# Attention with 64-row scores and pieces of the first merge product between its heads

## The chip, the cores and the metric

The kernel runs on 1 core of one Trainium2 chip. The metric is the device time of one execution in microseconds. The kernel before was timed three times: 2109.76, 2110.62 and 2114.48 us, median 2110.62. One further execution was profiled; it took 2112.3 us, and its span from the first instruction to the last is 2110.3 us.

## The reference

The reference is one inference step of a model of two layers on 384 tokens (128 of a prompt, 256 of a latent grid), each token 1024 wide, all in fp32. In each layer one input projection feeds three token mixers: a gated DeltaNet (GDN), a gated linear attention (GLA) and a differential attention of four heads. Each mixer's output (512 wide) goes through its own branch projection to 1024; the three are weighed by sigmoid gates (the merge logits, 3 x 1024 columns of the input projection) and added; an output projection, a residual and a layer norm follow, then a mixture of experts. Modulation vectors, linear in SiLU of a condition, shift, scale and gate these steps.

```python
# differential attention: q, k have two halves (s) of 64 per head
s = jnp.einsum('bqhsd,bkhsd->bshqk', qb, kf) * DIFF_DH ** -0.5
p = jax.nn.softmax(s, axis=-1)
w = p[:, 0] - lam * p[:, 1]
return jnp.einsum('bhqk,bkhe->bqhe', w, vf)
```

The prompt tokens attend to the prompt; the latent tokens attend to the latent tokens and to 128 cached keys.

## The kernel before

The whole step is one program, written out by hand as one instruction stream for each engine: TensorE (PE), VectorE (DVE), ScalarE (ACT), GpSimd (POOL) and SyncE (SP), which issues the loads of the weights. Semaphores tie them. No scheduler moves anything: the order in the code is the order on the engine. Tokens lie in three tiles of 128 (tile 0 the prompt, 1 and 2 the grid).

**Banks.** PSUM has eight banks. `take` gives TensorE the next one in rotation, after waiting until its last reader has freed it; `full` is the reader's wait for the data, `drained` a wait until a reader has freed a bank. Seven banks rotate (`turning`); the eighth collects modulation columns. In the GDN stage six rotate, and bank 6 (`FILL_BANK`) is kept for pieces of another product that are put between the steps there.

**Weights.** Weights come in blocks of 2 MB through a ring of three slots. `arrived` and `reserve` put a block at the end of the list `order`; SP loads the list in order, each block into the slot of the block three places earlier, once `reusable` says that it was used up.

**Modulation.** Blocks of the modulation weights are worked off in two ways. Some are turned by TensorE: `mod_rows` (L501) multiplies eight narrow pieces into four 32-column strips of one bank, ScalarE copies the bank to `mrow`, and `mod_columns` (L514) turns it into columns. Others are summed by VectorE (`mod_products`, L1782 and L1785); of these, `mod_sum_columns` (L534) or `gate_rows` (L542) makes columns or rows on TensorE.

**Attention** (twelve turns m: three tiles times four heads). On TensorE one turn holds, in this order: for a tile's first head the transposes of its queries (L858); the two scores of the head (L866); in the first three turns the transposes of keys (L846); at a tile's second head a block of modulation columns and one of rows; the transposes of the weights of head m - 2 (L879); the product of the weights of head m - 3 with the values (L889). The queries lie twice in a zeroed buffer, once with the rows of half 0 and once with those of half 1, so that each score is a product over all 128 rows. VectorE takes the maxima of the two scores (L2114, L2115), the weights of head m - 1 (L2124 to L2129) and copies the output of head m - 4 (L2137). ScalarE copies queries (L1599) and keys (L1585), does the exponentials (L1607) and copies the turned weights (L1619).

**Merge.** For each branch TensorE computes two halves of the merge logits (`tokens_product`, L463: 24 products of 128x512 over three tiles and eight pieces of the contraction), then the branch projection (L913). ScalarE takes the sigmoid of the logits, VectorE multiplies and adds. After the first half the attention's output is turned (`finish_branch`, L489). The output projection (L463 again) and the layer norm follow.

The functions that are touched, with the line numbers of the profile:

Of the kernel before, what the change touches and what calls it, by code (L numbers as in the profile page):

```python
# [118 lines left out]
def program(nc, a, consts, y_prompt, y_sample, new_gdn, new_gla, new_k, new_v):  # L119
# [5 lines left out]
    with ExitStack() as ctx:  # L125
# [223 lines left out]
        def dq_z(s, h):  # L349
            return u_att[:, s * W5 + h * P:s * W5 + (h + 1) * P]  # L350
# [98 lines left out]
        def _(pe):  # L449
# [116 lines left out]
            for l in range(DEPTH):  # L566
# [267 lines left out]
                mod_rows(*MOD_TURNED[l][0])  # L834
                def keys(t):
# [11 lines left out]
                    mm.then_inc(ready, 1)  # L847

                keys(0)
                for m in range(T * H + 3):  # L850
                    if m < T * H:
# [9 lines left out]
                        for s in range(2):  # L861
# [4 lines left out]
                            pe.matmul(ps[:, 0:hi - lo], dq_z(s, h), dk_all[:, h, :][:, lo:hi],  # L866
# [25 lines left out]
                mod_columns(*MOD_TURNED[l][3])  # L892


                for s in range(3):
                    for half in range(2):
                        slot = arrived(pe, ("merge", l, 2 * s + half))
                        i = first_sum + 2 + 2 * s + half
                        if i < (8 if l == 0 else 12):
                            reserve(("mod",) + MOD_SUMMED[i])  # L900
                        tokens_product(("mergel", 2 * s + half), l, lambda k: ring_in[slot][:, k, :])
                        chunk_end["merge", l, 2 * s + half] = (("mergel", 2 * s + half), l, T - 1)
                        if s == half == 0:
                            finish_branch(l, 2)
                        elif l == 0 and s * 2 + half < 5:
                            mod_sum_columns(i - 1)
# [10 lines left out]
                    chunk_end["branch", l, s] = ("branch", l, s, T - 1, 1)  # L917
                for k in range(KC):
# [266 lines left out]
        def _(pool):  # L1185
# [57 lines left out]
            for l in range(DEPTH):  # L1243
# [96 lines left out]
                pool.memset(u_att[:, 0:2 * W5], 0.0).then_inc(sem("dq_zeroed"), 1)  # L1340
# [58 lines left out]
        def _(act):  # L1399
# [57 lines left out]
            for l in range(DEPTH):  # L1457
# [128 lines left out]

                keys_in(0)
                for m in range(T * H + 2):
                    if m < T * H:
                        t, h = divmod(m, H)  # L1590
                        n = l * T * H + m
                        if h == 0:
                            ps, free = full(act, ("qt", l, t))
                            if t == 0:
                                act.wait_ge(sem("dq_zeroed"), l + 1)
                            else:
                                full(act, ("sc", l, m - 1, 1))
                            for s in range(2):
                                ins = act.activation(u_att[s * 64:s * 64 + 64, s * W5:(s + 1) * W5], ps[s * 64:s * 64 + 64, :], ACT.Copy)  # L1599
                            ins.then_inc(free, 1)  # L1600
# [10 lines left out]
                        if h == 1:  # L1611
                            mod_rows_in(*MOD_TURNED[l][t + 1])
                    if m > 1:
# [5 lines left out]
                        act.activation(dwt(n % 2)[:, 0:nk], ps[:, 0:nk], ACT.Copy).then_inc(free, 1)  # L1619
                branch_root(act, l, 2)  # L1620

                for s in range(3):
                    for half in range(2):
                        for t in range(T):
                            if s == half == 0 and t == T - 1:
                                branch_ot(act, l, 2)
                            ps, free = full(act, (("mergel", 2 * s + half), l, t))
                            if s == half == t == 0:
                                act.wait_ge(sem("kv_out"), 32 * (l + 1))
                            if s and half == 0 and t == 0:  # L1630
                                drained(act, ("branch", l, s - 1, T - 1, 1))
                            act.activation(mg[:, t, half * W5:(half + 1) * W5], ps[:, :], ACT.Sigmoid).then_inc(free, 1)  # L1632
                for k in range(KC):
# [52 lines left out]
        def _(dve):  # L1686
# [144 lines left out]
            for l in range(DEPTH):  # L1831
# [333 lines left out]
                if l == 0:  # L2165
                    mod_out(0, 1)
# [220 lines left out]
```

## Time and profile before

| what | us |
|---|---|
| median of three runs | 2110.62 |
| profiled execution, its own time | 2112.3 |
| its span | 2110.3 |
| attention, layer 0 (first modulation rows to first merge product) | 435.16 to 489.68 |
| attention, layer 1 | 1447.26 to 1499.77 |
| merge, layer 0 | from 489.68 |
| merge, layer 1 | from 1499.77 |

TensorE is busy for 1863.8 us, 88% of the span, VectorE 41%, ScalarE 20%, GpSimd 11%. The page's chain of the work that ended last is 65% TensorE, 15% DMA and 11% VectorE. Busy shares are means over stages with different limits, so the stages are looked at one by one. A product of TensorE in fp32 shows two records, so 24 products are 48 records. Records of pipelined products overlap: a record's duration is longer than what it adds to the time, and the chain of waits shows what it adds.

### The profile page before, as it was taken

The page shows a single profiled execution, that of the slowest core. Times are in us where ns is not written, and L with a number is a line of the kernel's source. Part 1 is how long each engine was busy: PE and PEld are TensorE (multiplying, and loading weights), DVE is VectorE, ACT ScalarE, POOL GpSimd, SP SyncE. Part 2 cuts the span into 40 slices and gives each one's busy share as a digit, 9 for nine tenths or more (in the row PEclk, how much of TensorE's full clock was granted, in tenths as well). Part 3 has the DMA queues.
Part 4 walks back from the last instruction along what each step waited for, and adds up shares of the span by engine and source line. Part 5 has one row for each costly group of instructions (what it writes and reads, how often), then busy time and mean ns, then how long its engine had stood idle before and what let it go on. Part 6 is the DMA issues. An engine that isn't in the chain of part 4 may idle for free.

```text
span 2110.3 us, 20964 instructions
## 1 busy us (share of the span) xinstructions
PE 1863.8 (88%) x7727; PEld 1001.1 (47%) x7727; DVE 874.5 (41%) x1865; ACT 425.4 (20%) x799; POOL 225.0 (11%) x239
## 2 busy tenths in 40 slices
PE   7999999989999958879599999998999995988983
PEld 3546766445444434225254666644544443424541
DVE  1537757737253340000563776674621134000006
ACT  1131152142000221111223213413300022111111
POOL 2233420000000000001002332100000000000000
PEclk9999999999999979999799999999999997999996
DMA  9631020454455369989822011126343236998393
GB/s 330 212 115 41 1 85 17 162 176 140 144 175 184 146 233 419 422 357 396 320 80 84 7 41 56 45 96 235 126 141 120 102 145 228 411 422 332 145 421 142
DMA packets 108572, 393.17 MB, mean 186 GB/s; under 512 B 6562, under 2 KB 6946, under 8 KB 83792
## 3 DMA queue, kind: packets, MB, share of 16 engines
q1 hardware_dynamic: 97456, 355.74, 44.6%
q0 software_dynamic: 11040, 36.43, 4.9%
q8 instruction: 47, 0.77, 0.1%
q14 instruction: 29, 0.24, 0.0%
HBM read 369.06 MB, written 23.08 MB: 186 GB/s over the span
## 4 chain that ended last, share of the span: by engine, by line
PE 65%; DMA 15%; DVE 11%; ACT 4%; issue 4%; SPq 1%; POOL 1%; DVEq 0%; POOLq 0%; ACTq 0%
PE bank L463 23%; DMA s_gla<-in_exp_w_up 9%; PE bank L1000 8%; PE bank L634 6%; PE bank L586 6%; PE bank L913 6%; PE bank L1021 3%; DMA ring<-in_exp_w_gate 2%; PE bank L650 2%; DMA qkvp<-token_rows,row_index 1%; DMA shared<-expert_rows 1%; DMA expert_rows<-shared,row_home 1%; PE bank L806 1%; PE bank L501 1%; PE bank L816 1%
## 5 line engine op out<-in xcount | busy, mean ns | idle before, releaser
L463 PE MATMUL bank<-ring,xt_gla 128*128 128x512 f32 x1248 | 541.3, 594 | 2.8 <-ACT xt_gla L1635 1.9
L463 PEld LDWEIGHTS bank<-ring,xt_gla 128*128 128x128 f32 x1248 | 235.9, 190 | 296.7 <-issue 294.3
L1000 PE MATMUL bank<-ring,shared 128*64 128x512 f32 x960 | 220.7, 606 | 18.7 <-POOLq L1364 17.3
L1000 PEld LDWEIGHTS bank<-ring,shared 128*64 128x64 f32 x960 | 105.1, 140 | 116.4 <-issue 43.1
L2268 DVE TENSOR_TENSOR shared<-shared,bank 128x512 f32<-128x512 f32 x20 | 21.1, 1054 | 323.5 <-PE bank L1000 323.5
L1021 PE MATMUL bank<-xt_gla,shared 128*64 128x512 f32 x320 | 144.6, 605 | 0.7 <-POOLq L1364 0.7
L634 PE MATMUL bank<-shared 128*128 128x128 f32 x1024 | 128.2, 281 | 10.1 <-DVE shared L1950 8.9
L634 PEld LDWEIGHTS bank<-shared 128*128 128x128 f32 x1024 | 121.3, 191 | 23.0 <-DVE shared L1950 15.0
L586 PE MATMUL bank<-xt_gla,ring 128*128 128x384 f32 x384 | 124.3, 487 | 2.1 <-DVE xt_gla L1731 2.1
L913 PE MATMUL bank<-ring,qkvp 128*128 128x512 f32 x288 | 124.7, 593 | 0.0
L1785 DVE SCALAR_TENSOR_TENSOR xt_gla<-ring,scol,xt_gla 128x512 f32<-128x512 f32 x168 | 112.3, 744 | 0.0
L1000 PE MATMUL bank<-xt_gla,shared 128*64 128x512 f32 x160 | 84.8, 680 | 29.8 <-POOLq L1364 29.8
L586 PEld LDWEIGHTS bank<-xt_gla,ring 128*128 128x128 f32 x384 | 72.9, 190 | 52.8 <-DVE xt_gla L1731 2.5
L1306 POOL TENSOR_TENSOR shared<-shared,cst 128x512 f32<-128x512 f32 x60 | 82.5, 1390 | 101.4 <-PE bank L634 57.2
L650 PE MATMUL bank<-ring,xt_gla 128*128 128x512 f32 x192 | 87.9, 595 | 4.5 <-ACT xt_gla L1509 3.2
L1021 PE MATMUL bank<-qkvp,shared 128*64 128x512 f32 x160 | 75.7, 617 | 13.8 <-ACT shared L1661 13.8
L913 PEld LDWEIGHTS bank<-ring,qkvp 128*128 128x128 f32 x288 | 54.6, 190 | 67.9 <-issue 67.9
L1000 PE MATMUL bank<-s_gla,shared 128*64 128x512 f32 x160 | 84.8, 680 | 0.0
L1632 ACT ACTIVATE shared<-bank 128x512 f32<-128x512 f32 x36 | 21.6, 599 | 293.3 <-PE bank L463 293.3
L2158 DVE TENSOR_TENSOR shared<-shared,bank 128x512 f32<-128x512 f32 x24 | 16.5, 688 | 142.5 <-PE bank L913 142.5
L1358 POOL DMA_INDIRECT qkvp<-token_rows,row_index x22 | 21.3, 970 | 499.8 <-ACT shared L1667 198.5
L1021 PE MATMUL bank<-shared 128*64 128x512 f32 x160 | 72.0, 593 | 0.0
(383 smaller groups left out, 2235.3 us busy)
## 6 DMA issues: line engine op xcount, KB each, us to landing
ring<-in_w_in SPq DMA_DIRECT2D x32, 2048.0 KB, 9.7
ring<-in_exp_w_gate SPq DMA_DIRECT2D x64, 1024.0 KB, 15.6
ring<-in_w_mod SPq DMA_DIRECT2D x24, 2048.0 KB, 8.4
ring<-in_exp_w_up SPq DMA_DIRECT2D x32, 1024.0 KB, 18.2
xt_gla<-in_exp_w_down SPq DMA_DIRECT2D x32, 1024.0 KB, 21.7
s_gla<-in_exp_w_up SPq DMA_DIRECT2D x16, 1024.0 KB, 23.0
qkvp<-in_exp_w_down SPq DMA_DIRECT2D x16, 1024.0 KB, 19.9
xt_gla<-in_exp_w_up SPq DMA_DIRECT2D x16, 1024.0 KB, 19.6
```

The costliest lines, as they stand in the source:

```text
L463: mm = pe.matmul(ps[:, 0:width], xtv[:, k, t * P:(t + 1) * P], w_of(k), start=(k == 0), stop=(k == KC - 1))
L501: mm = pe.matmul(ps[part:part + 32, :], scv[:, k, :], ring_in[slot][:, k, :], start=(k < 4), stop=(k >= 4))
L586: mm = pe.matmul(ps[:, 0:TOK], ring_in[slot][:, k, m % 4 * P:(m % 4 + 1) * P], xtv[:, k, :], start=(k == 0), stop=(k == KC - 1))
L634: mm = pe.matmul(ps[:, h * P:(h + 1) * P], lhs(h), rhs(h), start=True, stop=True)
L650: mm = pe.matmul(ps[:, :], xtv[:, k, t * P:(t + 1) * P], ring_in[slot][:, k, :], start=(k == 0), stop=(k == KC - 1))
L913: mm = pe.matmul(ps[:, :], ot[:, s * 4 + h, t * P:(t + 1) * P], ring_dn[slot][:, h, half * W5:(half + 1) * W5], start=(h == 0), stop=(h == ...
L1000: mm = pe.matmul(ps[u * SLOTS:(u + 1) * SLOTS, :], xg[:, at:at + SLOTS], w[u][:, k, :], start=(part == k == 0), stop=(part == 1 and k == 3))
L1021: mm = pe.matmul(banks[EXPERT_BANKS["out"][half]][u * SLOTS:(u + 1) * SLOTS, :], ht[:, at:at + SLOTS], w[u][:, m, half * W5:(half + 1) * W ...
L1306: pool.tensor_tensor(gd(d, "m").rearrange("p (h i) -> p h i", h=H), gd(d, "lt").rearrange("p (h i) -> p h i", h=H), fan(c(f"level{d}_{v}" ...
L1358: pool.indirect_dma_start(rows_in, None, token_rows[l], bass.IndirectOffsetOnAxis(row_index[:, :], 0))\
L1632: act.activation(mg[:, t, half * W5:(half + 1) * W5], ps[:, :], ACT.Sigmoid).then_inc(free, 1)
L1785: ins = dve.scalar_tensor_tensor(out=acc[:, cond, :], in0=w, scalar=scale, in1=acc[:, cond, :], op0=ALU.mult, op1=ALU.add)
```

## The change

The two scores of a head are now products over 64 rows each, of rows 0 to 63 and 64 to 127; the queries are copied once and there is no zeroed buffer. From the fourth turn of the attention on, `fill_merge` puts two of the 24 products of the first half of the merge logits between a turn's scores and its transposes, into bank 6; six banks rotate meanwhile. ScalarE copies these logits out by tiles (`early_logits`) and takes their sigmoid after the attention. The fourth block of modulation rows and its columns move behind the second half of the merge logits and behind branch 0. The blocks that VectorE sums come later in the list of loads, and VectorE takes them after the products of a branch instead of ahead of them.

```diff
+        def dq_t(t, h=None):
+            at = t % 2 * W5
+            return u_att[:, at:at + W5] if h is None else u_att[:, at + h * P:at + (h + 1) * P]
+        def sides(s):
+            return slice(s * DH, (s + 1) * DH)
+        EARLY_TILES = (0, 2, 1)
...
+                turning[0] = FILL_BANK
+                def fill_merge(m):
+                    if m == 0:
+                        slot0[0] = arrived(pe, ("merge", l, 0))
+                    t = EARLY_TILES[m // 4]
+                    if m % 4 == 0:
+                        fill_bank[0] = take(pe, (("mergel", 0), l, t), FILL_BANK)
+                    ps, ready = fill_bank[0]
+                    for k in range(m % 4 * 2, m % 4 * 2 + 2):
+                        mm = pe.matmul(ps[:, :], xtv[:, k, t * P:(t + 1) * P], ring_in[slot0[0]][:, k, :], start=(k == 0), stop=(k == KC - 1))
+                    if m % 4 == 3:
+                        mm.then_inc(ready, 1)
+                        chunk_end["merge", l, 0] = (("mergel", 0), l, t)
...
-                            pe.matmul(ps[:, 0:hi - lo], dq_z(s, h), dk_all[:, h, :][:, lo:hi],
+                            pe.matmul(ps[:, 0:hi - lo], dq_t(t, h)[sides(s), :], dk_all[sides(s), h, :][:, lo:hi],
                                       start=True, stop=True).then_inc(ready, 1)
...
-                            mod_rows(*MOD_TURNED[l][t + 1])
+                            if t < 2:
+                                mod_rows(*MOD_TURNED[l][t + 1])
+                    if m > 2:
+                        fill_merge(m - 3)
...
-                mod_columns(*MOD_TURNED[l][3])
+                turning[0] = 7
...
-                            if t == 0:
-                                act.wait_ge(sem("dq_zeroed"), l + 1)
-                            else:
-                                full(act, ("sc", l, m - 1, 1))
-                            for s in range(2):
-                                ins = act.activation(u_att[s * 64:s * 64 + 64, s * W5:(s + 1) * W5], ps[s * 64:s * 64 + 64, :], ACT.Copy)
-                            ins.then_inc(free, 1)
+                            act.activation(dq_t(t), ps[:, :], ACT.Copy).then_inc(free, 1)
...
+                    if m in (6, 10):
+                        early_logits(EARLY_TILES[(m - 3) // 4])
...
+                    for i in ((2, 3), (4, 5, 6), (7,))[s]:
+                        if first_sum + i < (8 if l == 0 else 12):
+                            mod_products(first_sum + i)
```

On TensorE, in the attention, before, from the transposes of the third tile's queries (L858) to the weights of the third head after: L866 are the scores, L879 the transposes of weights, L889 the products with values, L514 and L501 modulation columns and rows.

```order
L858 MATMUL bank<-cst,shared 128x128 x4
L866 MATMUL bank<-shared 128x384 x2
L879 MATMUL bank<-cst,shared 128x128 x3
L889 MATMUL bank<-shared 128x128 x3
L866 MATMUL bank<-shared 128x384 x2
L514 MATMUL bank<-cst,mrow 128x2 x4
L501 MATMUL bank<-ring,scol 32x512 x8
L879 MATMUL bank<-cst,shared 128x128 x3
L889 MATMUL bank<-shared 128x128 x3
L866 MATMUL bank<-shared 128x384 x2
L879 MATMUL bank<-cst,shared 128x128 x3
```

The same place now; L882, L890, L906, L916 and L520 are the same five operations, L868 the pieces of the merge.

```order
L882 MATMUL bank<-cst,shared 128x128 x4
L890 MATMUL bank<-shared 128x384 x2
L868 MATMUL bank<-ring,xt_gla 128x512 x2
L906 MATMUL bank<-cst,shared 128x128 x3
L916 MATMUL bank<-shared 128x128 x3
L890 MATMUL bank<-shared 128x384 x2
L520 MATMUL bank<-cst,mrow 128x2 x4
L868 MATMUL bank<-ring,xt_gla 128x512 x2
L906 MATMUL bank<-cst,shared 128x128 x3
L916 MATMUL bank<-shared 128x128 x3
L890 MATMUL bank<-shared 128x384 x2
L868 MATMUL bank<-ring,xt_gla 128x512 x2
```

Two products of the merge stand in every turn ahead of the transposes of weights; the last block of modulation rows has gone from here.

On SP, layer 0's loads before, from the attention's modulation blocks to branch 1: four turned blocks, merge half 0, a summed block, half 1, a summed block, branch 0 (`in_w_branch`), and so on by pairs.

```order
L1096 DMA ring<-in_w_mod 128x8x512 x4
L1096 DMA ring<-in_w_in 128x8x512
L1096 DMA ring<-in_w_mod 128x8x512
L1096 DMA ring<-in_w_in 128x8x512
L1096 DMA ring<-in_w_mod 128x8x512
L1096 DMA ring<-in_w_branch 128x4x1024
L1096 DMA ring<-in_w_in 128x8x512
L1096 DMA ring<-in_w_mod 128x8x512
L1096 DMA ring<-in_w_in 128x8x512
L1096 DMA ring<-in_w_mod 128x8x512
L1096 DMA ring<-in_w_branch 128x4x1024
```

The same place now: two turned blocks, merge half 0, the third turned block, half 1, branch 0, the fourth turned block; then half 2 and the first summed block.

```order
L1139 DMA ring<-in_w_mod 128x8x512 x2
L1139 DMA ring<-in_w_in 128x8x512
L1139 DMA ring<-in_w_mod 128x8x512
L1139 DMA ring<-in_w_in 128x8x512
L1139 DMA ring<-in_w_branch 128x4x1024
L1139 DMA ring<-in_w_mod 128x8x512
L1139 DMA ring<-in_w_in 128x8x512
L1139 DMA ring<-in_w_mod 128x8x512
L1139 DMA ring<-in_w_in 128x8x512
L1139 DMA ring<-in_w_mod 128x8x512
L1139 DMA ring<-in_w_branch 128x4x1024
```

Merge half 0 has moved ahead of the third turned block, branch 0 ahead of the fourth, and the summed blocks have moved two halves of merge logits later.

## Rows read from the trace of the kernel before

**Rows 1.** Busy time by stage: us, engines, then PEclk, DMA share, GB/s

```profile
433.00:490.00 57.00, 45.77 (x263) 29.09 (x262) 31.44 (x111) 29.80 (x80) 0.00 (x0) 0.91 0.56 185
490.00:684.00 194.00, 193.65 (x508) 90.19 (x506) 90.36 (x138) 13.78 (x24) 1.30 (x2) 1.00 0.47 163
```

**Rows 2.** Chain that ended last, layer 0 merge: start us, us, what

```profile
489.68 20.71 PE bank L463 x48
510.39 1.31 PE bank L489 x12
532.30 1.68 PE bank L534 x16
620.06 20.60 PE bank L463 x48
```

**Rows 3.** Chain that ended last, attention of layer 1

```profile
1447.26 1.90 PE bank L501 x16
1460.74 0.44 PE bank L858 x4
1477.04 1.91 issue
1484.94 0.79 PE bank L514 x8
1485.73 1.85 PE bank L501 x16
1487.58 0.48 PE bank L879 x3
1488.06 0.67 PE bank L889 x6
1488.73 0.66 PE bank L866 x2
1499.77 2.25 PE bank L463 x5
```

**Rows 4.** Chain that ended last, attention of layer 0

```profile
435.16 1.90 PE bank L501 x16
```

**Rows 5.** Timeline of TensorE, layer 1: start us, us, engine line op

```profile
1458.63 0.61 PE L866 MATMUL bank<-shared 128*128 128x128 f32 x4
```

**Rows 6.** Timeline of VectorE, layer 1: one turn per head

```profile
1472.30 0.56 DVE L2114 TENSOR_REDUCE small<-bank 128x1 f32<-128x384 f32 x1 [1.40 <-PE bank L866]
1475.24 0.55 DVE L2114 TENSOR_REDUCE small<-bank 128x1 f32<-128x384 f32 x1
```

**Rows 7.** Timeline of ScalarE, layer 1: queries into their buffer

```profile
1477.66 1.18 ACT L1599 ACTIVATE shared<-bank 64x512 f32<-64x512 f32 x2
```

**Rows 8.** Chain that ended last, GLA stage: products over other array shapes

```profile
343.01 1.01 PE bank L806 x4
344.01 1.06 PE bank L816 x4
...
351.27 2.79 PE bank L754 x12
```

**Rows 9.** Busy time in stretches of the attention, columns as in rows 1

```profile
441.00:446.00 5.00, 5.00 (x28) 4.54 (x32) 2.52 (x12) 2.57 (x10) 0.00 (x0) 0.56 1.02 375
446.00:449.00 3.00, 3.00 (x18) 0.69 (x11) 0.00 (x0) 0.15 (x1) 0.00 (x0) 0.60 0.05 15
1479.00:1481.00 2.00, 2.00 (x4) 1.12 (x5) 0.64 (x2) 0.00 (x0) 0.00 (x0) 0.56 0.03 8
```

**Rows 10.** DMA issues from 360 to 700 us: KB each, us to landing

```profile
ring<-in_w_mod SPq DMA_DIRECT2D x11, 2048.0 KB, 8.4
ring<-in_w_branch SPq DMA_DIRECT2D x3, 2048.0 KB, 12.6
```

**Rows 11.** Timeline of VectorE, layer 0 merge: one block of modulation sums

```profile
519.21 9.37 DVE L1785 SCALAR_TENSOR_TENSOR xt_gla<-ring,scol,xt_gla 128x512 f32<-128x512 f32 x14
621.61 0.88 DVE L1782 TENSOR_SCALAR xt_gla<-ring,scol 128x512 f32<-128x512 f32 x2
```

More of the change, by code:

```diff
@@ L834, in _ @@
                 mod_rows(*MOD_TURNED[l][0])
+                reserve(("mod",) + MOD_TURNED[l][1])
                 def keys(t):
@@ L891, in _, with sum_chunk @@
                         mm.then_inc(ready, 1)
-                mod_columns(*MOD_TURNED[l][3])
+                turning[0] = 7
+                def sum_chunk(n):
+                    if first_sum + n < (8 if l == 0 else 12):
+                        reserve(("mod",) + MOD_SUMMED[first_sum + n])
                 for s in range(3):
                     for half in range(2):
[L897 to L902, printed above, removed]
-                        if s == half == 0:
+                        if s == half == 0:
+                            continue
+                        j = 2 * s + half
+                        slot = arrived(pe, ("merge", l, j))
+                        if j == 1:
+                            place["branch", l, 0] = len(order)
+                            order.append(("branch", l, 0))
+                            reserve(("mod",) + MOD_TURNED[l][3])
+                        else:
+                            sum_chunk(j if s == 1 else j + 1)
+                        tokens_product(("mergel", j), l, lambda k: ring_in[slot][:, k, :])
+                        chunk_end["merge", l, j] = (("mergel", j), l, T - 1)
+                        if j == 1:
                             finish_branch(l, 2)
-                        elif l == 0 and s * 2 + half < 5:
-                            mod_sum_columns(i - 1)
+                            mod_rows(*MOD_TURNED[l][3])
+                        elif l == 0:
+                            mod_sum_columns(j)
                     slot = arrived(pe, ("branch", l, s))
@@ L917, in _ @@
                     chunk_end["branch", l, s] = ("branch", l, s, T - 1, 1)
+                    if s:
+                        sum_chunk(3 * s + 1)
+                    else:
+                        mod_columns(*MOD_TURNED[l][3])
                 for k in range(KC):
@@ L1619, in _ @@
                         act.activation(dwt(n % 2)[:, 0:nk], ps[:, 0:nk], ACT.Copy).then_inc(free, 1)
+                early_logits(EARLY_TILES[2])
                 branch_root(act, l, 2)
+                drained(act, (("mergel", 0), l, EARLY_TILES[-1]))
+                for t in range(T):
+                    act.activation(mg[:, t, 0:W5], mg[:, t, 0:W5], ACT.Sigmoid).then_inc(sem("first_gates"), 1)
+                act.wait_ge(sem("kv_out"), 32 * (l + 1))
                 for s in range(3):
                     for half in range(2):
+                        if s == half == 0:
+                            continue
                         for t in range(T):
-                            if s == half == 0 and t == T - 1:
-                                branch_ot(act, l, 2)
                             ps, free = full(act, (("mergel", 2 * s + half), l, t))
-                            if s == half == t == 0:
-                                act.wait_ge(sem("kv_out"), 32 * (l + 1))
                             if s and half == 0 and t == 0:
@@ L2139, in _ @@
                 finish(l, 2)
-                mod_out(1, l)
                 tmp = mtmp
                 for s in range(3):
-                    for half in range(2):
-                        i = first_sum + 2 + 2 * s + half
-                        if i < (8 if l == 0 else 12):
-                            mod_products(i)
                     for t in range(T):
@@ L2152, in _ @@
                             ps, free = full(dve, ("branch", l, s, t, half))
-                            drained(dve, (("mergel", 2 * s + half), l, t))
+                            if s == half == 0:
+                                dve.wait_ge(sem("first_gates"), l * T + t + 1)
+                            else:
+                                drained(dve, (("mergel", 2 * s + half), l, t))
                             if s == 0:
```

14 lines of the change are left out of this document (10 added, 4 removed).

## Prediction

> **What bounds the kernel now.** The view of busy time by stage comes first. In the 194 us of layer 0's merge TensorE (PE) works 193.65 us at a granted clock of 1.00; in the 57 us of the attention before it, it works 45.77 us at 0.91 [rows 1]. So the merge is bound by TensorE's own work and the attention is not. The chain of waits confirms it: in the merge it is TensorE alone, piece after piece without a gap: 20.6 to 20.7 us for a product over all tokens (48 records, two for each of its 24 fp32 products, so 0.86 us for one), 1.31 us for the transposes of a branch, 1.68 us for a block of modulation columns [rows 2]. In the attention the chain goes back and forth between TensorE and VectorE (DVE). From the first modulation rows to the first merge product it lasts 1499.77 - 1447.26 = 52.5 us in layer 1 and 489.68 - 435.16 = 54.5 us in layer 0 [rows 2 to 4].
>
> Inside, VectorE's turn for one head takes 1475.24 - 1472.30 = 2.94 us where it waits for nothing [rows 6]. TensorE's work for one head is 0.66 us for each of the two scores (two records), 0.48 for three transposes, 0.67 for three products with the values [rows 3]: 2.47 us. So VectorE sets the pace, and TensorE has holes.
>
> **The change part by part.** What leaves the merge: one of its products over all tokens, 20.6 us in each layer. What it gains: the last block of modulation rows (1.85 us) and its columns (0.79 us) [rows 3], 2.6 us, which leave the attention. Nothing else of TensorE's is added there. Net per layer: -18.0 us.
>
> What the attention gains: from the fourth head on, two of the 24 products stand between a head's scores and the transposes of the weights two heads earlier. I work out when the stage now ends, first for layer 1. The fourth head's scores start at 1458.63, 11.4 us after the stage's begin [rows 3, 5]. The queries are now copied once over 128 rows instead of twice over 64; the two took 1.18 us [rows 7], so 0.6 us is saved: 10.8 us. From there TensorE has this to do:
> - 24 products of the merge, 0.86 us each: 20.6 us.
> - Scores of heads 5 to 12. The two of a head now use 64 rows each, in different halves of the array, into different banks. If they run side by side they cost 0.66 us and not 1.32. No row of this trace has two row halves at once; column strips it has: eight products of 512 columns, four strips wide, take 1.85 us instead of 8 x 0.86 = 6.9 [rows 3]. Bounds: 0.66 side by side, 1.32 one after the other; I take 0.66, nearest to the strips. To this comes the change of the array's shape: products of 256 columns in shapes with 64 columns or 64 rows take 1.01 and 1.06 us for two (four records), in the full shape 2.79/3 = 0.93 [rows 8]: 0.08 to 0.13 a change, two changes a head, so 0.2 us. 8 x 0.86 + 0.4 for the short fourth head: 7.3 us.
> - Two transposes of queries, 0.44 each; two blocks of columns, 0.79 each; one of rows, 1.85 [rows 3]: 4.3 us.
> - Transposes of weights, 8 x 0.48 and three short ones at a third: 4.3 us. Products with values, 8 x 0.67 and four at a third: 6.2 us.
>
> That is 42.7 us of work. A full head is now 0.86 + 1.72 + 0.48 + 0.67 = 3.73 us on TensorE, more than VectorE's 2.94, so TensorE sets the pace. A head's weights are wanted two of TensorE's turns after its scores, 7.5 us, and VectorE makes them by the end of its own next turn, 2 x 2.94: these waits are hidden. If that cover fails, the pieces come on top (third rival). Not hidden: where the queries of the next tile are turned, TensorE idles until ScalarE has copied them, 1.91 us before the tile's first scores [rows 3]; with one copy 1.3, twice: 2.6 us. Six banks rotate instead of seven, and the second score of a head now takes the bank that VectorE's last copy of the turn frees. The trace has no such rotation; nothing (TensorE is already slower) to one copy and reduction, 0.8 us a head, for eight heads. I take 1.0 us in all. End: 10.8 + 42.7 + 2.6 + 1.0 = 57.1 us, 4.6 more than the 52.5 in layer 1.
>
> The clock: in the 52.5 us are stretches at about half clock, as 1479 to 1481 at 0.56, right after the idle 1.91 us; in layer 0 the 8 us from 441 run at 0.56 and 0.60 [rows 3, 9]. The pieces fill the later holes, so I count the rest of the stage at full clock. The hole before the first scores stays, shorter by 0.6 us, and no piece runs there yet. In layer 0 the slow 8 us cost 5 x 0.44 + 3 x 0.40 = 3.4 us; whether they return is open (0 to 3.4), I take half. Layer 0: 57.1 + 1.7 - 54.5 = +4.3 us.
>
> The Trainium skill ("TensorEngine Tiling (Array Packing)", Tiling Modes) says that changing the tiling mode drains TensorE, which speaks against two changes a head; the trace prices such a change at 0.08 to 0.13 us [rows 8], and the sum holds it. The strips' eight products show 16 records and end in 1.85 us, four abreast [rows 3]. The Trainium skill ("TensorE: Matmul & The Clock Gate", Part 3) has matmuls start and end strictly in program order; by that, two scores of two records each would overlap by one record alone, take 3 x 0.33 us and add 2.6 us a layer: some 5 us, 2089. By that rule the strips could not end so, and its case is counted under the first rival.
>
> The order of the weights: three slots, each loaded when the block three places earlier is used up. Count from the end of the attention in layer 0: second merge half to 20.6, transposes 21.9, modulation rows 23.8, branch 0 to 44.4, columns 45.2, third half to 65.8. The sum that TensorE asks for next gets its block when branch 0 is done (44.4); a load takes 8.4 us [rows 10], VectorE's sum 0.88 + 9.37 = 10.2 us [rows 11]: done at 63.0, 2.8 us early. The tightest other place is the last merge half: its slot is freed by a sum that VectorE starts 621.61 - 620.06 = 1.55 us after branch 1 [rows 2, 11]: 110.4 + 1.55 + 10.2 + 8.4 = 130.6, wanted at 132.7. If both loads take 12.6 us, as the second of a pair does [rows 10], TensorE waits 1.4 and 2.1 us. I take nothing and keep 3.5 for the range. Layer 1 has two sums there and no columns that wait for them. The last sum of layer 0 now ends some 13 us after the merge, under the 41 us of the two output products, which hide it. The removed clearing of the queries' buffer lay on GpSimd, off the chain: nothing.
>
> Sum: layer 1 -18.0 + 4.6 = -13.4; layer 0 -18.0 + 4.3 = -13.7; together -27.1. The profiled execution took 2112.3 us (span 2110.3), 1.7 above the median: 2085.2 for it, 2083.5 beside the median. Forecast: 2084 us.
>
> Its bounds: without changes of shape, bank waits and the slow start -34 us, 2076; with bank waits of 0.8 us a head, the whole slow start and 3.5 us of waits for weights -11, 2100. All of these at once are unlikely: its own range is 2077 to 2092.
>
> **Rivals.** First: the two scores of a head run one after the other. Then 8 x 0.66 = 5.3 us more a layer, less some bank waits; -17 us, 2093. For it: no row shows row halves together, and each score has its own bank wait and signal. Against it: the strips.
>
> Second: the weights' new order bites harder than counted, in layer 0 at every sum, four times by 4 us beyond the slack: -27 + 16, 2100. For it: sums stand nearer to their use. Against it: the DMA share in the merge is 0.47 [rows 1].
>
> Third, slower: the pieces go onto the chain. TensorE works in order; if six banks and the pieces tie its turn to VectorE's, a head costs 0.86 + 2.94 + 0.48 + 0.67 = 4.95 us instead of 3.73, over 12 heads +14.6, the attention 71.7 us, and the holes bring back the low clock, which cost some 3 us a layer. Then +4.2 in layer 1 and about the same in layer 0: 2119. It decides from 18.0 us more per layer, a stage of 70.5 us. For it: there were waits for VectorE's copies before. Against it: weights are wanted two turns late.
>
> **How the numbers follow.** The forecast 0.69, the first rival 0.17, the second 0.07, the third 0.04, no gain at all (pieces that cost what they save) 0.03. The first two rivals are faster too. A difference under 0.2% (4.2 us) is about what a measurement of this kernel can't tell from no change. Faster 0.93, within 0.03, slower 0.04. The range takes in the forecast's own and the first rival: 2076 to 2095.
>
> **What would show it.** The merge of layer 0 should last 176 us instead of 194, layer 1's 18 less as well, with no wait of TensorE at the modulation columns or the last merge half. The attention should last 55 to 60 us with TensorE nearly full from the fourth head on. The two scores of a head should start within some hundredths of a microsecond of each other; 0.6 us apart is the first rival. A merge with holes before columns is the second; an attention over 65 us with VectorE as the releaser of the transposes is the third and would make the forecast wrong.

## The result: 14 us faster where 27 were forecast, and the profile after

| | before | after |
|---|---|---|
| median (five runs each) | 2110.99 us | 2096.63 us (2089.45 to 2100.95) |
| ratio | | 0.993, interval 0.9909 to 0.9952 |
| profiled execution, span | 2112.3, 2110.3 us | 2094.04, 2092.3 us |

The kernel was timed beside the one before in four more series: 2093.62 against 2110.82 (ratio 0.9913), 2087.56 against 2111.78 (0.9888), 2089.67 against 2110.86 (0.9899), 2092.82 against 2111.51 (0.9915). All 29 runs lie between 2080.85 and 2106.02 us, median 2091.3. The forecast was 2084 with a range to 2095; the first median lies 1.6 us above the range, the five medians 4 to 13 above the forecast.

Busy time by stage after (attention and merge of layer 0, two pieces of that attention, attention and merge of layer 1, and the stretch between the layers; us, then busy time of PE, PEld, DVE, ACT, POOL, then PEclk, DMA share, GB/s). They answer to [rows 1, 9]:

```profile
436.96:499.28 62.32, 58.02 (x282) 32.54 (x282) 30.63 (x109) 27.50 (x77) 0.00 (x0) 0.92 0.31 100
499.28:675.50 176.22, 176.21 (x485) 82.36 (x483) 79.84 (x121) 15.41 (x26) 1.09 (x2) 1.00 0.53 185
442.00:446.00 4.00, 3.93 (x20) 3.18 (x20) 1.99 (x11) 2.08 (x10) 0.00 (x0) 0.51 1.02 338
446.00:449.00 3.00, 3.00 (x18) 1.67 (x22) 0.50 (x2) 0.58 (x3) 0.00 (x0) 0.50 1.02 382
1444.43:1502.08 57.65, 53.35 (x282) 29.91 (x282) 30.67 (x109) 27.27 (x77) 0.00 (x0) 1.00 0.33 108
1502.08:1671.15 169.07, 169.06 (x420) 75.21 (x419) 50.68 (x74) 15.40 (x26) 1.07 (x2) 1.00 0.46 162
675.50:1444.43 768.93, 668.19 (x2966) 367.32 (x2970) 343.01 (x722) 165.48 (x289) 97.68 (x95) 0.95 0.51 196
```

The merge is full of TensorE's work, as before, and shorter by one product. The attention is now nearly full too (53.4 of 57.65 us in layer 1). Both attentions issue the same instructions, but layer 0's takes 4.7 us longer: TensorE runs at half clock there for 10.2 us from its first scores on.

The chain that ended last in layer 0's merge (start us, us, what), answering to [rows 2]:

```profile
499.28 20.60 PE bank L469 x48
519.88 1.31 PE bank L495 x12
521.20 1.85 PE bank L507 x16
...
543.85 0.79 PE bank L520 x8
544.63 20.71 PE bank L469 x48
...
654.78 20.72 PE bank L952 x48
```

Every piece begins where the last one ends: no wait for weights, rows or columns.

TensorE's timeline over one full head of layer 0 (start us, us, engine line op, operands, records), answering to the head's pieces of [rows 3]:

```profile
483.62 0.92 PE L890 MATMUL bank<-shared 64*128 64x384 f32 x4
484.46 1.98 PE L868 MATMUL bank<-ring,xt_gla 128*128 128x512 f32 x4
486.29 0.49 PE L906 MATMUL bank<-cst,shared 128*128 128x128 f32 x3
486.61 0.83 PE L916 MATMUL bank<-shared 128*128 128x128 f32 x6
487.38 1.18 PE L890 MATMUL bank<-shared 64*128 64x384 f32 x4
```

The next head's scores start 3.76 us later. The four records of two scores end within 0.92 us, and the two first records start 0.007 us apart: the scores run side by side. Two pieces follow. A row's last record overlaps the next row, so starts are subtracted: 0.84 for the pair, 1.83 for the pieces. The holes that are left, and one pair that takes longer, the same in both layers (in brackets the idle time and what ended it):

```profile
442.07 0.80 PE L890 MATMUL bank<-shared 64*128 64x128 f32 x4 [2.23 <-ACT shared L1641]
...
456.43 0.92 PE L890 MATMUL bank<-shared 64*128 64x384 f32 x4 [0.73 <-issue]
...
460.03 0.92 PE L890 MATMUL bank<-shared 64*128 64x384 f32 x4 [0.43 <-DVE otok L2186]
...
469.27 1.62 PE L890 MATMUL bank<-shared 64*128 64x384 f32 x4
...
478.97 0.92 PE L890 MATMUL bank<-shared 64*128 64x384 f32 x4 [0.17 <-DVE otok L2186]
```

The pair of the eighth head (469.27) and that of the twelfth (487.38, 1.18 us) hold a wait that no bracket shows: the second score starts 0.71 and 0.27 us after the first, each time 0.055 us after VectorE's copy of an attention output (L2186) has ended, whose bank it takes.

### The profile page after: what moved, and what is told of

Its sections match the earlier page's. It is cut to its first block, busy times and chain, and to the rows that moved or that the text cites. A ratio compares the mean times of both kernels' runs of the same rounds, so it can differ in the third digit from the quotient of the medians.

```text
span 2092.3 us, 20958 instructions
## 1 busy us (share of the span) xinstructions
PE 1860.1 (89%) x7727; PEld 997.5 (48%) x7727; DVE 871.9 (42%) x1865; ACT 426.5 (20%) x799; POOL 222.3 (11%) x237
## 4 chain that ended last, share of the span: by engine, by line
PE 66%; DMA 15%; DVE 10%; ACT 4%; issue 3%; SPq 1%; POOL 1%; DVEq 0%; POOLq 0%; ACTq 0%
PE bank L469 21%; DMA s_gla<-in_exp_w_up 9%; PE bank L1043 8%; PE bank L640 6%; PE bank L592 6%; PE bank L952 6%; PE bank L1064 3%; DMA ring<-in_exp_w_gate 2%; PE bank L868 2%; PE bank L656 2%; DMA qkvp<-token_rows,row_index 1%; DMA shared<-expert_rows 1%; DMA expert_rows<-shared,row_home 1%; PE bank L890 1%; PE bank L507 1%
## 5 line engine op out<-in xcount | busy, mean ns | idle before, releaser
L469 PE MATMUL bank<-ring,xt_gla 128*128 128x512 f32 x1152 | 499.8, 593 | 2.8 <-ACT xt_gla L1684 1.9
L469 PEld LDWEIGHTS bank<-ring,xt_gla 128*128 128x128 f32 x1152 | 217.4, 190 | 274.1 <-issue 271.6
L2320 DVE TENSOR_TENSOR shared<-shared,bank 128x512 f32<-128x512 f32 x20 | 21.1, 1054 | 322.7 <-PE bank L1043 322.7
L656 PE MATMUL bank<-ring,xt_gla 128*128 128x512 f32 x192 | 87.9, 595 | 4.5 <-ACT xt_gla L1551 3.2
L1702 ACT ACTIVATE shared<-bank 128x512 f32<-128x512 f32 x44 | 24.2, 595 | 235.7 <-PE bank L1032 235.7
L1678 ACT ACTIVATE shared<-bank 128x512 f32<-128x512 f32 x30 | 17.9, 596 | 264.8 <-PE bank L469 264.8
```

What stands on the lines that cost most here:

```text
L469: mm = pe.matmul(ps[:, 0:width], xtv[:, k, t * P:(t + 1) * P], w_of(k), start=(k == 0), stop=(k == KC - 1))
L656: mm = pe.matmul(ps[:, :], xtv[:, k, t * P:(t + 1) * P], ring_in[slot][:, k, :], start=(k == 0), stop=(k == KC - 1))
L1702: act.activation(xg[:, half * W5:(half + 1) * W5], ps[:, :], ACT.Copy).then_inc(free, 1)
```

## The experiments

The theory at the start: the edits do to TensorE's work what was forecast, and the missing gain is TensorE's clock, which falls in holes of the attention and at places that vary. Rivals: scores that don't run side by side; waits from the new order of the weights; pieces that cost on the chain. Each version was timed in one series with the kernel before, on the same chip; the changed kernel of the same series is the one to compare with. Low clock is a granted clock of 0.5, full clock 1.00. The attention's length is counted from the end of the gate rows (the products ahead of the first modulation rows) to the first merge product behind it.

**The changed kernel once more** (no edit).

> The changed kernel once more, unaltered. Theory A (the missing gain is half-clock time whose place changes from execution to execution, in stages that the change does not touch): attention of layer 1 57.6 us again (within 0.5), merges 176.2 and 169.1 us, but the low-clock stretches outside the attention lie elsewhere than at 29, 145, 732 and 1152 us, and the five times spread over some 8 us or more, 2088 to 2101, going with the mean clock (0.960 fastest, 0.955 slowest), while the kernel before spreads less. Theory B (the change itself brings those stretches on): the same stretches at the same places, times within 2 us of 2097.

Measured: 2093.62 us (2087.20 to 2106.02). Low clock stood at the same places of the program as in the first profile, 10.2 us from layer 0's first scores among them, as theory B has it; but one kernel's runs differ by 19 us, as theory A has it. Neither holds whole, and the fifth profile below limits the first reading.

**The scores alone**: 64 rows and one copy of the queries in the kernel before, nothing else changed.

```diff
-pe.matmul(ps[:, 0:hi - lo], dq_z(s, h), dk_all[:, h, :][:, lo:hi],
+pe.matmul(ps[:, 0:hi - lo], dq_t(t, h)[sides(s), :], dk_all[sides(s), h, :][:, lo:hi],
...
```

> The kernel before with the 64-row scores and the single copy of the queries alone. If both scores run side by side the chain loses 0.66 us in most heads and 0.6 us at each of three tiles: attention 52.5 to about 48.5 us in layer 1 and 54.5 to about 51 in layer 0, total 7 us faster than before, near 2104. If VectorE's turn of 2.94 us is what counts there and hides the scores: 2 us faster, from the copies of the queries alone.

Measured: 2121.16 us, ratio 1.0041 (1.0021 to 1.0061): 10.3 us slower than before instead of 7 or 2 faster. The two attentions before, and its own:

```profile
435.16:489.68 54.52, 43.29 (x257) 28.27 (x258) 31.12 (x111) 28.61 (x78) 0.00 (x0) 0.91 0.57 192
1447.26:1499.77 52.51, 41.45 (x257) 27.11 (x258) 31.16 (x111) 28.56 (x78) 0.00 (x0) 0.94 0.58 199
```

```profile
432.87:487.15 54.28, 42.97 (x257) 24.33 (x258) 30.99 (x111) 26.80 (x75) 0.00 (x0) 0.87 0.58 193
1449.09:1507.69 58.60, 47.64 (x257) 26.91 (x258) 31.04 (x111) 26.91 (x75) 0.00 (x0) 0.80 0.53 179
```

The first branch of the expectation overlooked that VectorE sets a head's pace there (2.94 us, [rows 6]), so that shorter scores only lengthen TensorE's holes; the second overlooked the clock, which is lower, 0.87 and 0.80 against 0.91 and 0.94 before. The attentions together are 5.9 us longer than before's 54.52 + 52.51, and 10.2 longer than in the second profile of the kernel before (below). Whether the wider holes alone lower the clock, or the half-filled rows too, this run does not separate; the version with useless work below speaks for the holes.

**The change with scores over 128 zero-padded rows** (the edit above undone in the changed kernel, with the clearing and the two copies).

> The changed kernel with the scores over 128 rows from the zeroed buffer, as before, the pieces and the new order kept. Theory of the forecast (TensorE is full from the fourth head on): each of eight full heads 0.66 us longer less 0.2 us that no change of the array's shape costs, and 0.6 us at each of three tiles: attention of layer 1 from 57.6 to some 62.5 us, total 10 us slower than the changed kernel in the same call. Rival (VectorE or the waits set the pace): under 3 us slower.

Measured: 2096.83 us, ratio 0.9928 (0.9907 to 0.9950), 3.2 above the changed kernel of the same series, where 10 were expected and under 3 by the rival; attentions of 61.51 and 61.81 us against 62.30 and 57.64. A pair costs 0.45 us more here (1.29 against 0.84), eight heads 3.6 a layer. Layer 1 takes 4.2 us longer, with 3.4 us of low clock; layer 0 has 3.4 us of it too, where the changed kernel has 10.2, which gave the longer pairs back.

**The change without pieces** in the attention; the first merge half is done whole behind it.

```diff
-                    if m > 2:
-                        fill_merge(m - 3)
...
+                tokens_product(("mergel", 0), l, lambda k: ring_in[slot0[0]][:, k, :], tiles=EARLY_TILES)
...
```

> The changed kernel with the first half of the merge logits worked off in one piece after the attention instead of in pieces inside it; the 64-row scores, the moved modulation rows and the new order of the weights kept. If the new order costs nothing, merges 20.6 us longer than in the changed kernel (196.8 and 189.7), attention about 46 us, and the total within 2 us of the kernel with the 64-row scores alone. If the order costs waits, TensorE shows holes before the modulation columns or the last merge half of layer 0, and the total is slower than that kernel by them. Against the changed kernel it should be 18 to 20 us slower: that is what the pieces alone are worth.

Measured: 2122.51 us, ratio 1.0053 (1.0029 to 1.0076), 28.9 slower than the changed kernel and within 1.4 of the scores alone. Its two attentions:

```profile
430.64:485.69 55.05, 43.32 (x233) 26.18 (x234) 30.45 (x109) 26.15 (x74) 0.00 (x0) 0.78 0.34 113
1447.62:1500.46 52.84, 40.99 (x234) 24.99 (x234) 30.61 (x109) 25.92 (x74) 0.00 (x0) 0.84 0.36 118
```

The pieces lengthen the attentions by 12.0 us together and take 41.2 out of the merges, 29.2. They are the whole gain, and more than the 18 to 20 expected: without them the attentions take 55.05 and 52.84 us and not 46, at a clock of 0.78 and 0.84. The new order of the weights costs nothing that can be seen.

**A first piece before the first scores**, the others a head earlier, the merge half's weights loaded before a modulation block.

```diff
+                reserve(("merge", l, 0))
                 reserve(("mod",) + MOD_TURNED[l][1])
...
+                            if t == 0:
+                                fill_merge(0)
...
-                    if m > 2:
-                        fill_merge(m - 3)
+                    if 2 < m < T * H + 2:
+                        fill_merge(m - 2)
...
```

> The changed kernel with the first piece step a turn of TensorE earlier: it stands in the idle 2.2 us between the first query transposes and the first scores; the others follow one head earlier, and the weights of the merge half are loaded ahead of a modulation block. Clock theory: the idle before the first scores is what lets the clock fall for 10.2 us in layer 0, so that stretch shrinks to 3.4 us or less there; with 1.7 us of work moved into an idle place in each layer the attention gets shorter by 3 to 6 us in layer 0 (62.3 before) and by 1 to 2 us in layer 1 (57.65): 4 to 8 us below the changed kernel on the same chip. Rival, scores over half the rows let the clock fall by themselves: the 10.2 us stay, 2 to 3.5 us below. Rival, the weights come too late in layer 0: TensorE waits before the first scores, no gain or slower.

Measured: 2104.34 us, ratio 0.9969 (0.9956 to 0.9982), slower than the changed kernel by 16.8. Its two attentions up to the last piece of the merge half, the chain behind layer 0's last piece, and TensorE's timeline there:

```profile
434.24:488.53 54.29, 51.72 (x268) 28.15 (x268) 30.32 (x108) 26.44 (x74) 0.00 (x0) 1.00 0.21 77
1446.48:1500.76 54.28, 51.73 (x267) 28.17 (x268) 30.36 (x108) 26.39 (x74) 0.00 (x0) 1.00 0.21 77
```

```profile
488.53 10.51 DMA ring<-in_w_in
499.03 0.04 issue
```

```profile
488.66 1.74 PE L919 MATMUL bank<-shared 128*128 128x128 f32 x12
499.08 22.28 PE L469 MATMUL bank<-ring,xt_gla 128*128 128x512 f32 x46 [8.67 <-DMA ring<-in_w_in]
```

There is no low clock up to there. The last products with the values (L919) end at 490.40, 56.2 us after the stage's begin: the attentions are some 6 and 1.5 us shorter than 62.24 and 57.65, about as expected. But the second merge half now stands three places behind the first in the ring, so its load is issued when the last piece is done (488.53). It takes 10.51 us, in layer 1 9.04, of which TensorE idles 8.67 and 7.21. The weights were the danger, at another place than I had named.

**The same with scores over 128 rows.**

> The same early first piece, with scores over 128 zero-padded rows as in the kernel before. If the half-filled rows are what keeps the clock low at the start of layer 0, this one has no low clock there (3.4 us in the version with 128 rows and late pieces) and, as in that one, at most 4 us come from the scores' longer work: 0 to 4 us slower than the early piece with 64 rows, about 2090 to 2095. If the scores' own time counts in full (0.6 us a head, 8 heads, two layers), it is 10 us slower than the early piece with 64 rows.

Measured: 2107.90 us, 3.6 above the last; no low clock in the attentions, which take 56.82 us up to the last piece (54.29 there), and the same wait.

**The scores alone, with useless work** in TensorE's holes.

```diff
                         ps, ready = take(pe, ("wt", n))
+                        if m >= 3:
+                            pe.matmul(ps[:, :], xt[:, 0:P], xt[:, 0:W5], start=True, stop=True)
```

> The version with only the 64-row scores (2121.2 measured, 10.3 above the kernel before), with one full product of 512 columns, two records of 0.43 us, added before the transposes of the weights in each of 11 turns a layer; its result is overwritten at once. 22 products, 18.9 us of TensorE work that serves nothing. Clock theory: TensorE's holes in that version are about 0.9 us a turn and the products fill them; the low clock in the attention (13.7 us in layer 0, 23.9 in layer 1) falls to 10 us or less a layer, and the time goes down, to 2105 to 2114, although there is more work. Rival, the 64-row scores or the changed banks cost time by themselves: the added work makes it slower or leaves it, 2120 to 2135.

Measured: 2112.88 us, ratio 1.0006 (0.9985 to 1.0026), against 1.0041 (1.0021 to 1.0061) without the useless work, on another chip. Its attentions, in an execution of 2122.32 us:

```profile
434.79:490.68 55.89, 50.70 (x280) 28.93 (x280) 30.98 (x111) 27.36 (x75) 0.00 (x0) 0.91 0.56 188
1454.18:1510.52 56.34, 51.03 (x279) 28.12 (x280) 31.02 (x111) 27.08 (x75) 0.00 (x0) 0.91 0.55 186
```

22 products of 0.86 us cost nothing: 112.2 us for both attentions against 112.9, at 0.91 against 0.87 and 0.80. The sign is the clock theory's; the size is not settled by this run.

**The changed kernel, third time**, beside the last three.

> The changed kernel once more, beside the three others on the same chip: 2094 to 2097 by the 11 runs so far (2087 to 2106). If low-clock stretches outside the attention lie where they lie by chance, its profile shows other places than 29, 145, 315, 730 to 762 and 1150 us; if they belong to the program, the same.

Measured: 2087.56 us (2080.85 to 2093.54); attentions 62.24 and 57.65, the places of low clock the same, but for those at 1150 and 1326 us, which are gone.

**The first modulation rows into the hole** before the first scores.

```diff
-                mod_rows(*MOD_TURNED[l][0])
+                reserve(("mod",) + MOD_TURNED[l][0])
...
+                            if t == 0:
+                                mod_rows(*MOD_TURNED[l][0])
...
```

> The changed kernel with the first block of modulation rows (1.85 us of TensorE) moved behind the first key and query transposes, into the idle 2.2 us before the first scores, and on ScalarE the copy of those rows and the exponential with its table load behind the copies of keys and queries. No slot of the weights changes. From the rows to the first scores it is 5.1 us in the changed kernel; then 2.8: 2.3 us less a layer. Clock theory: without the hole the low clock at the start of layer 0 (10.2 us in all three profiles of the changed kernel) is gone or 3.4 us, another 3 to 5 us: layer 0's attention 62.2 to about 55 to 57, layer 1's 57.5 to 55.2, in all 8 to 10 us below the changed kernel on the same chip. Rival, the low clock does not hang on the hole: 4.6 us below. Rival, VectorE or the rotation of six banks sets the first heads' pace: 0 to 2 us.

Measured: 2086.77 us, ratio 0.9891 (0.9868 to 0.9913). The attentions:

```profile
432.57:488.05 55.48, 53.24 (x282) 29.76 (x281) 30.54 (x109) 27.26 (x77) 0.00 (x0) 1.00 0.34 113
1434.40:1490.39 55.99, 53.17 (x281) 29.69 (x280) 30.58 (x109) 27.24 (x77) 0.00 (x0) 1.00 0.34 112
```

6.7 and 1.7 us shorter than in the changed kernel of the same series, 8.4 together as expected; the layers differ by 5.0, the low clock. But the medians differ by 2.9 alone.

**The same, and pieces before the scores** at the fifth and ninth head.

> As the version with the late rows, and at the fifth and ninth head the two products of the merge stand between the query transposes and the scores (now behind the scores), in the idle 0.73 us. TensorE's pace holds: 0.7 us less at two places in two layers, 2 to 3 us below the version with late rows alone. Rival, the scores come 1.2 us later to VectorE and the weights two turns later are late: as the late rows alone, or 1 to 4 us slower.

Measured: 2097.21 us, 10.4 above the late rows: the side of the rival, and dearer. What comes late is VectorE's copy of an output (L2191), the end of its turn: it frees the bank of the next head's scores, TensorE idles 2.22 us before the sixth head's and 1.96 before the tenth's, and low clock follows these holes in both layers:

```profile
452.28 0.92 PE L894 MATMUL bank<-shared 64*128 64x384 f32 x4 [2.22 <-DVE otok L2191]
453.13 1.75 PE L520 MATMUL bank<-cst,mrow 128*128 128x2 f32 x8
454.81 3.64 PE L507 MATMUL bank<-ring,scol 128*32 128x512 f32 x16
```

The same columns and rows take 1.05 and 1.92 at full clock (layer 1 of the changed kernel).

**The kernel before once more**, for its profile.

> The kernel before once more, for its profile. The first profile of it has the stretch between the two layers' attentions 761.9 us long, without low clock at about 29, 145 and 1152 us, the three profiles of the changed kernel 764.1 to 767.3 us. If the change itself lowers the clock in stages that it does not touch, this profile is as the first: 761 to 763 us. If it is chance, it lies anywhere between 761 and 768, with low clock at one of those three places.

Measured: 2105.03 us. The stretch between the layers is as in its first profile to 0.2 us (761.6 and 761.4, from the mixture's transposes to layer 1's gate rows), although the low clock at 29 us appears now. Its attentions:

```profile
433.89:486.48 52.59, 41.45 (x257) 26.99 (x258) 31.09 (x111) 28.59 (x78) 0.00 (x0) 0.94 0.60 199
1444.30:1494.35 50.05, 38.31 (x257) 25.37 (x258) 30.99 (x111) 28.49 (x78) 0.00 (x0) 1.00 0.62 209
```

They are 1.9 and 2.5 us shorter than in the profile that I worked from. The stretch's length speaks for a lasting difference between the kernels, the new place of low clock for chance; these two profiles don't decide it.

**The changed kernel, fourth time**, beside these.

> The changed kernel beside these on the same chip: 2087 to 2097 by the three medians so far. Layer 0's attention 62 us with 10.2 us of low clock from its start, layer 1's 57.5 with none, as in its three profiles.

Measured: 2089.67 us. Its attentions:

```profile
435.14:497.32 62.18, 57.88 (x281) 32.42 (x282) 30.61 (x109) 27.49 (x77) 0.00 (x0) 0.92 0.32 101
1439.03:1496.68 57.65, 53.36 (x282) 29.92 (x282) 30.68 (x109) 27.27 (x77) 0.00 (x0) 1.00 0.32 108
```

From the profile of the kernel before in this series to this one the spans fall by 15.3 us: attentions +9.6 and +7.6, merges -17.8 and -17.7, the stretch between +1.6, start and end +1.4. That is the whole.

**Useless products in the hole** before the first scores; no chain gets shorter.

```diff
+                            if m == 0 and s == 0:
+                                for _ in range(2):
+                                    pe.matmul(ps[:, :], xt[:, 0:P], xt[:, 0:W5], start=True, stop=True)
                             if h == 0 and s == 0:
                                 drained(pe, ("qt", l, t))
```

> The changed kernel with two products of 512 columns (1.7 us) that serve nothing in the idle 2.23 us before the first scores of each layer; ScalarE's copies, for which the scores wait, stay as they are, so no chain gets shorter. If the low clock at layer 0's start comes from that hole, it is gone (10.2 us in four profiles of the changed kernel): layer 0's attention 62.7 to 57.5 to 58.5 us, layer 1's as before (58.1), the whole about 5 us below the changed kernel on the same chip. Rival, the late rows shortened the stage by their chain alone and the low clock left by chance: 62 to 63 us, no gain.

Measured: 2086.09 us (2084.30 to 2086.67, four runs), ratio 0.9871 (0.9848 to 0.9894), 6.7 below the changed kernel of the same series. The products, the first scores and the two attentions:

```profile
437.99 1.88 PE L889 MATMUL bank<-xt_gla 128*128 128x512 f32 x4
440.34 0.49 PE L893 MATMUL bank<-shared 64*128 64x128 f32 x4 [0.46 <-ACT shared L1644]
```

```profile
435.28:492.87 57.59, 55.06 (x285) 30.53 (x286) 30.61 (x109) 27.29 (x77) 0.00 (x0) 1.00 0.33 109
1437.63:1495.23 57.60, 55.08 (x286) 30.54 (x286) 30.67 (x109) 27.24 (x77) 0.00 (x0) 1.00 0.33 109
```

The first scores take 0.49 us instead of 0.80, and both attentions 57.6. ScalarE's copy still releases the scores, and the stage is as long as the changed kernel's at full clock (57.65): no chain got shorter, what the useless work changes here is the clock. For the whole time the gain isn't settled: the two ratios' intervals touch (up to 0.9894 here, from 0.9892 in the changed kernel), and the changed kernel's own medians lie between 2087.56 and 2096.63.

**The late rows again.**

> The version with late rows once more. In its first profile the two attentions were 6.8 and 1.7 us shorter than in the changed kernel, 8.5 in all, but the medians differed by 2.9 (2086.8 and 2089.7) and the stages that neither touches were longer by 5. If that is scatter: both attentions again 55.9 and 56.4 us, and the median 5 to 9 us below the changed kernel. If the clock takes back elsewhere what it gives here: again within 3 us of it.

Measured: 2087.53 us, ratio 0.9876 (0.9854 to 0.9898), 5.3 below the changed kernel of the same series; attentions 56.35 and 55.78, at full clock.

**The changed kernel, fifth time**, beside these two.

> The changed kernel beside these two on the same chip: 2087 to 2097; attentions 62.7 and 58.1 us, as in its four profiles.

Measured: 2092.82 us. The expected attentions did not come:

```profile
432.86:490.50 57.64, 53.34 (x281) 29.90 (x282) 30.61 (x109) 27.30 (x77) 0.00 (x0) 1.00 0.32 109
1431.77:1492.60 60.83, 56.53 (x281) 31.48 (x282) 30.68 (x109) 27.39 (x77) 0.00 (x0) 0.94 0.32 103
```

With the same hole of 2.23 us in both layers, the low clock is gone in layer 0 and there in layer 1. So the hole doesn't bring it every time: in four of five profiles in layer 0, in one of five in layer 1. Where the hole was filled (early piece with either form of the scores, late rows twice, useless products) it came in none of ten attentions; in the early pieces that is counted up to the wait for weights.

The version with late rows beats the kernel before in both its series; against the changed kernel it has 2.9 and 5.3 us, with intervals that still touch.

## Why the prediction was wrong, step by step

The merge: right. 176.22 us in layer 0 against 176 forecast, 17.7 to 17.8 less in either layer against 18.0.

The pairs of scores: right, 0.84 us against 0.66 + 0.2, in six of the eight full heads of a layer. The first rival, scores one after the other, is out. So is the case of 3 x 0.33 us, which would have made it 0.99 and the changes of shape. It rested on a wrong reading: two scores' first records start 0.007 us apart, the second records follow in the same order. The order of program that I cited (the Trainium skill, "TensorE: Matmul & The Clock Gate", Part 3) is kept so; that the passes of one product must be done before the next product's begin was my addition.

A head of TensorE: 3.76 against 3.73 us. The weights' order: no wait, as forecast. The attention at full clock is 57.6 us against 57.1, and part of that is luck, for errors cancel: the query turns idle 0.73 each instead of 1.3, 1.1 less; the waits for banks are 1.6 a layer instead of 1.0 (0.43 and 0.17 before pairs, 0.71 and 0.27 within two others); two pieces behind scores take 1.83 instead of 1.72, some 0.9 over the stage.

The step that failed is the clock in layer 0: "whether they return is open (0 to 3.4), I take half", 1.7 us. In four of five profiles the low clock came back whole and longer, 10.2 us instead of 6.8: 62.2 us against 57.6, a term of 4.6. I had named its place, the hole that no piece fills, and still halved the price. That the hole brings it is shown by filling it, five of ten attentions against none of ten; why it comes in some executions and not in others is open. A rule that I did not weigh bears on this: the Trainium skill ("TensorE: Matmul & The Clock Gate", "A second HAM failure mode: psum-queue depth-cycling") says that a TensorE which idles briefly and often can swing between its two clocks. The trace agrees in kind, but here single holes were enough: 2.23 us before the first scores, 2.22 in the version with pieces before the scores.

The second part of it is the base. I read 54.5 and 52.5 us for the attentions before from one execution that held low clock; the second profile has 52.59 and 50.05, with less of it. On that the change costs 9.6 and 7.6 us instead of 4.3 and 4.6, 8.3 more. They are 4.4 from the base, 3.4 from layer 0's clock and 0.5 from the rest of the sum, and the larger part of the 11.8 us by which this pair of profiles falls short of 27.1. The low clock that I let the pieces remove isn't there in every execution of the kernel before.

In the first pair of profiles the 8.8 us above the forecast (2094.04 against 2085.2) are: layer 0's attention 3.5, layer 1's 0.5, the merges 0.4, the stages that the change doesn't touch 4.4. In the pair of profiles taken in one series on one chip, these stages differ by 3.0. Whether that is chance or hangs on where the program stands when the clock is set is open: the stretch between the layers was 761.4 and 761.6 us before, 762.8 to 766.7 in five profiles of the changed kernel, 761.8 and 767.9 in two of the late rows. The rest of the miss is the first series itself, whose median lies 2.6 us above its profiled run and highest of five.

The range failed at the same place: its upper end held serial scores, but nothing for the clock beyond 3.4 us and no scatter of a kernel whose runs spread over 25 us.

## What to carry to other kernels

Work moved into an engine's holes gains twice when it keeps the clock up: here 41.2 us of work made the attentions only 12.0 longer. A hole that is left can cost more than its length, though not every time: here 2.23 us idle were followed by up to 4.6 us of loss in half of the attentions. Before an operation is made shorter, see whether its engine sets the pace: the shorter scores alone gained nothing. Before trusting one profile as the base of a sum, compare its granted clock, stage by stage, with a second one.

## What the runs showed that I had not expected

Two useless products of 0.86 us before the first scores of each layer cost nothing: both attentions took 57.6 us at full clock, where four of five profiles of the changed kernel have 62.2 in layer 0 (the kernel's medians, 2086.09 against 2092.82 us, go the same way, with intervals that touch). 22 of them cost nothing in another version. With scores over half the rows, alone, the attentions ran at a granted clock of 0.80 to 0.87 and the kernel was 10.3 us slower. Identical instructions in two layers of one execution took 62.2 and 57.65 us, by the clock alone.
